# Modulation vectors, their sums, and attention products of a three-layer transformer kernel: two vectors moved beside the expert query projection, a six-slot ring, wider products

**Trace summary.** How to read it: one execution, slowest core, us unless ns; L and a number is a source line. 1 busy time by engine, 2 the same in 40 slices (tenths; PEclk the granted TensorE clock), 3 DMA queues, 4 the chain that set the end, 5 groups by cost and what they waited for, 6 DMA issues and landing times.

```text
span 1751.1 us, 32585 instructions
## 1 busy us (share of the span) xinstructions
PE 1689.7 (96%) x11345; PEld 1499.2 (86%) x11350; DVE 1217.0 (69%) x2234; ACT 916.3 (52%) x1748; POOL 555.4 (32%) x224
## 2 busy tenths in 40 slices
PE   6998999999999998999999999998999999799998
PEld 3976899999999997888888878966799999589997
DVE  5366429599529983877777758769588877656666
ACT  3454554545469983555555454257544445564443
POOL 0960568989875554000000006301300005120000
PEclk9998999999999999999999999888999999999999
DMA  8954455555543335988888654353477764045653
GB/s 332 320 197 130 163 172 185 180 180 180 182 166 109 120 108 196 333 289 290 289 289 291 195 176 135 108 204 121 157 260 279 275 219 144 25 123 190 184 188 108
DMA packets 98427, 341.16 MB, mean 195 GB/s; under 512 B 12147, under 2 KB 16003, under 8 KB 98340
## 3 DMA queue, kind: packets, MB, share of 16 engines
q1 hardware_dynamic: 93988, 336.01, 56.8%
q10 hardware_dynamic: 4352, 4.02, 0.7%
HBM read 337.87 MB, written 1.07 MB: 194 GB/s over the span
## 4 chain that ended last, share of the span: by engine, by line
PE 89%; DVE 4%; ACT 3%; DMA 3%; issue 1%; SPq 0%; DVEq 0%; ACTq 0%
PE banks L625 25%; PE banks L626 25%; PE banks L627 25%; PE banks L938 3%; DMA arena<-in_ada 2%; PE banks L799 1%; PE banks L773 1%; PE banks L812 1%; PE banks L696 1%; DVE arena L1626 1%; DMA ada_ring<-in_ada 1%; PE banks L686 1%; ACT arena L1273 1%; PE banks L669 1%; DVE arena L1733 1%
## 5 line engine op out<-in xcount | busy, mean ns | idle before, releaser
L581 POOL TENSOR_TENSOR weights_low<-ring,weights_high 128x1024 fp32r<-128x1024 f32 x220 | 555.2, 2536 | 990.8 <-DVE ht_low L1701 606.0
L1233 ACT ACTIVATE weights_high<-ring 128x1024 fp32r<-128x1024 f32 x480 | 505.6, 1054 | 474.9 <-PE banks L627 468.8
L625 PE MATMUL banks<-ht_high,weights_high 128*128 128x256 f32 x2008 | 579.5, 289 | 2.6 <-DVE ht_low L1701 2.4
L626 PE MATMUL banks<-ht_low,weights_high 128*128 128x256 f32 x2008 | 568.7, 283 | 0.0
L627 PE MATMUL banks<-ht_high,weights_low 128*128 128x256 f32 x2008 | 568.5, 283 | 0.0
L625 PEld LDWEIGHTS banks<-ht_high,weights_high 128*128 128x128 f32 x2008 | 385.6, 192 | 9.1 <-issue 6.1
L626 PEld LDWEIGHTS banks<-ht_low,weights_high 128*128 128x128 f32 x2008 | 385.8, 192 | 2.9
L627 PEld LDWEIGHTS banks<-ht_high,weights_low 128*128 128x128 f32 x2008 | 385.4, 192 | 0.0
L1681 DVE TENSOR_TENSOR weights_low<-ring,weights_high 128x1024 fp32r<-128x1024 f32 x260 | 317.6, 1223 | 40.6 <-ACT weights_high L1233 35.0
L625 PE MATMUL banks<-weights_high,ga_parts 128*128 128x512 f32 x504 | 197.5, 392 | 5.6 <-DVE ga_parts L1988 5.5
L627 PE MATMUL banks<-weights_high,ga_parts 128*128 128x512 f32 x504 | 196.6, 390 | 0.0
(11 more groups left out here) (273 smaller groups left out, 2321.3 us busy)
## 6 DMA issues: line engine op xcount, KB each, us to landing
ring<-in_stream SPq DMA_DIRECT2D x490, 512.0 KB, 3.6
arena<-in_ada SPq DMA_DIRECT2D x88, 512.0 KB, 4.3
ada_ring<-in_ada SPq DMA_DIRECT2D x56, 512.0 KB, 4.3
arena<-bias_rows ACTq DMA_DIRECT2D x1, 2048.0 KB, 18.9
X<-in_x SPq DMA_DIRECT2D x1, 1024.0 KB, 5.9
out<-X SPq DMA_DIRECT2D x4, 256.0 KB, 2.0
arena<-arena ACTq DMA_DIRECT2D x8, 127.5 KB, 2.9
arena<-in_norm_final SPq DMA_DIRECT2D x1, 512.0 KB, 4.5
```

The source lines that it names most:

```text
L581: pool.tensor_tensor(WL[:, c % SLOTS, :], ring[:, c % SLOTS, :], WH[:, c % HIGHS, :], ALU.subtract)\
L625: pe.matmul(out, wh, xh, start=start, stop=False, **kw)
L626: pe.matmul(out, wh, xl, start=False, stop=False, **kw)
L1233: act.activation(WH[:, c % HIGHS, :], ring[:, c % SLOTS, :], ACT.Copy).then_inc(S["high_ready"], 1)
```

**Old kernel.**

- time, median of 3 runs (lowest, highest): 1753.93 us (1751.85, 1755.33)
- profiled execution: its own time, and its span: 1752.91 us, 1751.1 us
- mean granted TensorE clock: 0.975 of full speed
- TensorE matmul busy: 1689.7 us, 96% of the span
- VectorE busy: 1217.0 us, 69%
- ScalarE busy: 916.3 us, 52%
- GpSimd busy: 555.4 us, 32%
- moved by DMA: 341.16 MB, 195 GB/s
- chain that ended last: 89% TensorE, 4% VectorE, 3% ScalarE, 3% DMA

**Computes.**

```python
def first_block(x, c, w_ada, b_ada, ...):
    mod = jnp.einsum('bd,lde->lbe', jax.nn.silu(c), w_ada) + b_ada[:, None, :]
    sh1, sc1, g1, sh2, sc2, g2 = jnp.split(mod[l], 6, axis=-1)
    h = modulate(rms_norm(x, norm_attn[l]), sh1, sc1)        # h * (1 + scale) + shift
    x = x + g1[:, None, :] * hybrid_mixer(h, w_in[l], w_out[l], rel_bias)
    h = modulate(rms_norm(x, norm_ffn[l]), sh2, sc2)
    x = x + g2[:, None, :] * peer_ffn(h, peer_wq[l], peer_subkeys[l], peer_u[l], peer_v[l])
    return rms_norm(x, norm_final)

def compressed_attention(q, kc, vc):     # kc, vc: 15 compressed tokens for each of 4 key heads
    s = jnp.einsum('bshgd,bnhd->bhgsn', q, kc) * dh ** -0.5
    ...                                  # mask, softmax
    return jnp.einsum('bhgsn,bnhd->bshgd', p, vc), p

def second_block(x, c, ...):
    for i in range(2):                   # layer 0: nsa_mixer, layer 1: swa_sink_mixer
        mod = jax.nn.silu(c) @ ada_w[i] + ada_b[i]
        sh1, sc1, g1, sh2, sc2, g2 = jnp.split(mod, 6, axis=-1)
        h = modulate_2(rms_norm_2(x, norm_g[i, 0]), sh1, sc1)
        y = mixer(h)                     # nsa: three branches (cmp, sel, win), gated and summed
        x = x + (1 + g1)[:, None, :] * rms_norm_2(y, norm_g[i, 1])
        h = modulate_2(rms_norm_2(x, norm_g[i, 2]), sh2, sc2)
        y = squared_relu_mlp(h, mlp_w_up[i], mlp_w_down[i])
        x = x + (1 + g2)[:, None, :] * rms_norm_2(y, norm_g[i, 3])
    return x
```

**Patch.** Vectors 12 and 13 are no longer accumulated during `att2` but during `wq`, through eight slots, and TensorE sums them after the fourteenth output block of `wq`; VectorE now makes the low parts of the `wq` chunks 2 to 15 and of the first four `out2` chunks, which GpSimd made before. During `att1` the two rings of two slots become one of six. At the start of the second layer only vectors 6, 7 and 11 are summed, as columns; vector 8 is summed in two halves during `att2`, and 9 and 10 after `out2`, where 12 and 13 were. In the attentions two heads share a mask or bias product, and where they share a key head also a value product. The compressed steps (`cmp`) take zero-padded keys and values: two heads in one score product, one transpose for four heads, one scaling instruction, two value products. Work areas move in the arena.

```diff
-BY_DVE = [FIRST_CHUNK[name] + i for name, first, n in [("qk1", 0, 2), ("wq", 0, 2), ("v", HIGHS, NKEYS + 2), ("mlp2", 0, 64 + 2),
+BY_DVE = [FIRST_CHUNK[name] + i for name, first, n in [("qk1", 0, 2), ("wq", 0, 16), ("v", HIGHS, NKEYS + 2), ("out2", 0, HIGHS), ("mlp2", 0, 64 + 2),
...
-ADA_MIXER1, ADA_OUT1 = [A_Y, A_Y + D], [A_XN, A_XN + D]
+ADA_QK1 = [A_Y, A_Y + D]
+ADA_WQ = [A_BIAS + i * D for i in range(8)]
+A_ACC_WQ = [A_XN, A_XN + D]
+ADA_ATT1 = [A_REL, A_ACC, A_XN, A_XN + D, A_Y, A_Y + D]
...
-A_ACC2 = [(i + 1) * D for i in range(6)]
-A_ACC3 = {12: A_SPARE, 13: A_WIN + D, 15: A_WIN, 16: A_WIN + D, 14: A_WIN + 2 * D, 17: A_WIN + 3 * D}
-ADA_ORDER = [*range(14), 15, 16, 14, 17]
-
-ADA_ROWS = [A_Y, A_ACC + 5 * D, A_P, A_XN, A_P, A_P, A_P, A_P]
-
-
-ADA_BEFORE = dict(start=0, qk1=DB, mixer1=2 * DB, out1=3 * DB, peer=4 * DB, layer2=5 * DB, mixer2=11 * DB, mlp2=13 * DB)
+A_ACC2 = {v: i * D for i, v in enumerate([8, 9, 10, 6, 7, 11])}
+A_ACC3 = {15: A_WIN, 16: A_WIN + D, 14: A_WIN + 2 * D, 17: A_WIN + 3 * D}
+ADA_ORDER = [*range(5), 12, 13, 5, *A_ACC2, 15, 16, 14, 17]
+
+ADA_ROWS = {0: A_Y, 1: A_ACC + 5 * D, 4: 6 * D}
+
+
+ADA_BEFORE = dict(start=0, qk1=DB, mixer1=2 * DB, out1=3 * DB, wq=4 * DB, peer=6 * DB, layer2=7 * DB, mlp2=13 * DB)
...
-        SUM_BANK = {0: 5, 1: 5, 2: 7, 3: 5, 4: 7, 5: 3, 6: 7, 7: 7, 8: 6}
-        ROW_CALLS = [1, 3, 5]
+        SUM_BANK = {0: 5, 1: 5, 2: 7, 3: 5, 4: 5, 5: 7, 6: 3, 7: 6, 8: 7, 9: 7, 10: 6}
+        ROW_CALLS = [1, 4]
...
+            def load_ada_att1(k):
+                slot = k % len(ADA_ATT1)
+                sp.dma_start(A(ADA_ATT1[slot], D), a["ada"][3 * DB + k]).then_inc(S[f"ada_att1_slot{slot}"], 16)
+            load_chunks(SLOTS + 2 * DB, chunk["out1"] + 4)
+            sp.wait_ge(S["ik_sums"], 2)
+            sp.wait_ge(S["xt_ready"], DB // 2)
+            for k in range(4):
+                load_ada_att1(k)
+            load_chunks(chunk["out1"] + 4, chunk["out1"] + SLOTS)
+            sp.wait_ge(S["ada_used"], ADA_BEFORE["mixer1"])
+            for k in range(4, 2 * DB):
+                if k >= len(ADA_ATT1):
+                    sp.wait_ge(S["ada_used"], ADA_BEFORE["mixer1"] + k - len(ADA_ATT1) + 1)
+                load_ada_att1(k)
+            def load_ada_wq(k):
+                slot = k % len(ADA_WQ)
+                sp.dma_start(A(ADA_WQ[slot], D), a["ada"][5 * DB + k]).then_inc(S[f"ada_wq_slot{slot}"], 16)
+            sp.wait_ge(S["values_done"], len(att1))
+            for k in range(8):
+                load_ada_wq(k)
+                if k % 2:
+                    load_chunk(chunk["wq"] + k // 2)
+            load_chunks(chunk["wq"] + 4, chunk["wq"] + SLOTS)
+            for k in range(8, 2 * DB):
+                load_chunk(chunk["wq"] + k)
+                sp.wait_ge(S["ada_used"], ADA_BEFORE["wq"] + k - len(ADA_WQ) + 1)
+                load_ada_wq(k)
 
             start, beside = chunk["v"] + 4, chunk["v"] + 12
-            load_chunks(ahead, start)
+            load_chunks(chunk["wq"] + 2 * DB, start)
...
-            for i in range(2 * DB):
-                load_ada(i, ADA_LAYER3, ADA_BEFORE["mixer2"] + i - 1 if i >= 2 else None, 12 * DB + i, "ada3_slot")
-                if 1 <= i <= SLOTS:
-                    load_chunk(chunk["out2"] + i - 1)
+            load_chunks(chunk["out2"], ahead)
...
-            lows(chunk["wq"] + 2, chunk["subkeys"])
...
-                    pe.wait_ge(S["cmp_taken"], 2)
+                    pe.wait_ge(S["cmp_taken"], 6)
                 if kind == "dsa" and g == 2:
                     pe.wait_ge(S["sel_ready"], t + 1)
                 outs = [banks[:, 2 * (n % 2) + j % 2, (j // 2) * T:(j // 2) * T + w] for j in range(4)]
-                for j in range(4):
+                for pair in range(2 if kind == "cmp" else 0):
+                    o = banks[:, 2 * (n % 2) + pair, :].rearrange("p (i c) -> p i c", i=2)[:, :, 0:w]
+                    pe.matmul(o, Q2[:, 2 * g + pair, tile[t]], KCC[:, g, :, :], start=True, stop=False, skip_group_check=True)
+                for j in range(0 if kind == "cmp" else 4):
                     h = 4 * g + j
                     hp = half[h % 2]
                     pe.matmul(outs[j], queries(s, h)[hp, tile[t]], keys(s, h)[hp, 0:w], start=j < 2, stop=False,
...
+                for par in range(2):
+                    o = banks[:, 2 * (n % 2) + par, :].rearrange("p (i c) -> p i c", i=2)[:, :, 0:w]
+                    last = o[:, :, w - P:w] if w >= P else None
+
+                    def mask(m):
+                        return m.unsqueeze(1).to_broadcast([P, 2, m.shape[-1]])
                     if kind in ("moba", "dsa"):
-                        m = pe.matmul(o, flip, BIAS[:, 4 * g + j, T - w:T], start=False, stop=kind == "moba",
+                        first = 4 * g + par
+                        m = pe.matmul(o, flip, BIAS[:, first:first + 3:2, T - w:T], start=False, stop=kind == "moba",
                                       skip_group_check=True)
                     if kind == "dsa":
-                        m = pe.matmul(o, ident_b[:], sel_b[:, t, 0:w], start=False, stop=True, skip_group_check=True)
+                        m = pe.matmul(o, ident_b[:], mask(sel_b[:, t, 0:w]), start=False, stop=True, skip_group_check=True)
                     if kind in ("sel", "win"):
-                        m = pe.matmul(last, ident_b[:], mask_b[:, 0, P:T], start=False, stop=True, skip_group_check=True)
+                        m = pe.matmul(last, ident_b[:], mask(mask_b[:, 0, P:T]), start=False, stop=True, skip_group_check=True)
...
+                if s["kind"] == "cmp":
+                    m = pe.transpose(banks[:, 4, 0:P], PACKED[:, n % 2, :], ident)
+                for j in range(0 if s["kind"] == "cmp" else 4):
                     for kt in range(-(-w // P)):
...
-            def values(s, vals):
+            def values(s, vals, shared):
                 n, t, g, w, u = s["n"], s["t"], s["g"], width(s), s["unit"]
                 pe.wait_ge(S["pt_taken"], n + 1)
                 if s["first"] and u >= 2:
                     pe.wait_ge(S["y_low_ready"], u - 1)
                 kts = -(-w // P)
-                for jj in range(2):
+                if s["kind"] == "cmp":
+                    for pair in range(2):
+                        m = pe.matmul(banks[:, 6 + u % 2, pair * P:(pair + 1) * P], VCC[:, g, pair, :], PT[:, n % 2, 0, 0, :],
+                                      start=False, stop=s["last"], skip_group_check=True)
+                elif shared:
                     for kt in range(kts):
-                        ww = min(P, w - kt * P)
-                        for j in (2 * jj, 2 * jj + 1):
-                            m = pe.matmul(banks[half[j % 2], 6 + u % 2, (j // 2) * P:(j // 2 + 1) * P],
-                                          vals(s, 4 * g + j, kt)[0:ww], PT[0:ww, n % 2, j, kt, :],
-                                          start=s["first"] and j < 2 and kt == 0, stop=s["last"] and kt == kts - 1,
-                                          skip_group_check=True)
+                        for par in range(2):
+                            m = pe.matmul(banks[half[par], 6 + u % 2, 0:T], vals(s, 4 * g, kt), PT[:, n % 2, par::2, kt, :],
+                                          start=s["first"] and kt == 0, stop=s["last"] and kt == kts - 1, skip_group_check=True)
...
+            def summed_wq(m):
+                if m == 13:
+                    pe.wait_ge(S["ada_used"], ADA_BEFORE["peer"])
+                    ada_columns([A(first, D) for first in A_ACC_WQ], 3)
+            product("wq", 16, h_rhs, lambda k: h_ready(1, k), summed_wq)
...
-            layer2_rows = [A(first, D) for first in A_ACC2[2:]]
-
-            def summed_2():
-                pe.wait_ge(S["x_ready"], x_group(1, 1, 1))
-                ada_row_half(layer2_rows, 2, 0)
-                ada_columns([A(first, D) for first in A_ACC2[:2]], 4)
             pe.wait_ge(S["gate_rows_taken"], 2)
-            norm_transpose(2, summed_2)
-            ada_row_half(layer2_rows, 2, 1)
+            norm_transpose(2, lambda: ada_columns([A(A_ACC2[v], D) for v in (6, 7)], 5))
+            ada_columns([A(A_ACC2[11], D)], 6)
             pe.wait_ge(S["rope_loaded"], 16)
-            roped_product("nsa", 16, ROPES2, 0, 2, lambda: ada_turned(4, 5))
+            roped_product("nsa", 16, ROPES2, 0, 2)
...
+            def half_sum(hf):
+                for b in range(4 * hf, 4 * hf + 4):
+                    at = T + b
+                    m = pe.matmul(banks[:, SUM_BANK[7], at:at + 1], A(A_ACC2[8], D)[:, b * P:(b + 1) * P], ones[:, 0:1], start=False, stop=True,
+                                  skip_group_check=True)
+                if hf:
+                    m.then_inc(S["ada_summed"], 1)
...
-            norm_transpose(3, lambda: summed_3(ADA_BEFORE["mlp2"], (12, 13), 6))
-            keep_busy(6, 13 - SUM_BANK[6])
+            norm_transpose(3, lambda: ada_columns([A(A_ACC2[v], D) for v in (9, 10)], 8))
```

(115 more changed lines are left out.)

97 lines of the change are left out of this document (45 added, 52 removed).

**After the run.** The kernel needs nearly the same time, 0.46% less.

The changed kernel takes 1744.35 us (median of 5 runs, 1740.68 to 1745.98), beside 1752.63 us of the kernel before (5 runs): a ratio of 0.9954 with a 95% interval of 0.9936 to 0.9973. It is faster by 8.3 us, where 18 were forecast. The profiled execution took 1745.61 us, its span 1743.5 us.

A forecast was written before the change was run, and what follows sets the result against it. The prediction took the four changed stages to be near TensorE's pace or held by a chain through VectorE. It summed 5 + 4 + 10 + 2 - 3 = 18 us saved, giving 1736 us, range 1722 to 1748.

The forecast's parts named there:

- second attention: Fourteen pieces leave VectorE and score, transpose, value and mask products shrink; 10 us off its 80.0 us.
- start of the second layer: The 3.60 us row product between the transpose halves, its second half and the rows' turning go; about 4 us saved.
- first attention: Of two waits for modulation pieces in the chain, 4.84 and 4.51 us, about 5 of 9.4 us saved.
- query projection: Takes sixteen pieces and fourteen more low parts beside its 47.0 us, VectorE busy 1.4; costs 3 us.
- the ring: In the first attention, six slots let modulation pieces arrive ahead; about 5 us saved, VectorE work staying.
- the wait ahead of the residual: Second layer: the wait for the last pieces goes, worth 2 us, the output product ending about the same time.
- VectorE would lose over 20 us: In the second attention, VectorE, busy 66.0 us, loses over 20 us, 17.9 us of it from fourteen pieces.
- TensorE loses about 8 us: In the second attention, fewer score instructions and transposes and smaller value and mask products cut TensorE by about 8 us.
- the strongest way to a slower kernel: Second attention: clock falls from 0.83 to 0.5, products take 25 us longer, near 1771 us; slower by over 0.2%: 0.05.
- transfers and VectorE would keep up: In the query projection, sixteen pieces and fourteen more low parts fit, and transfers are expected to keep up.
- one two-vector sum on TensorE, 3 us: In the query projection, the cost of taking in the pieces: one two-vector sum on TensorE, 3 us.

**Why the prediction missed, and what the runs showed.**

**The outcome.** The kernel went from 1752.6 to 1744.4 us. The main cause is the second attention, 7.5 us shorter, mostly since sixteen pieces left VectorE there: with fifteen piece-sized instructions put back on VectorE alone, the stage went from 84.2 to 90.0 us and the kernel to 1754.5 us. The start of the second layer gave 4.1 us, since TensorE lost row products from the path, and the first attention 3.4. The gain stopped at 8.3 us because the query projection, which took the pieces in, got 6.0 us longer. The 18 us that were forecast shrank to 8.3 mostly in two terms, 3 us too little charged for the query projection and 2.5 us too much expected of the second attention; the ring and the wait ahead of the residual gave 1.6 and about 1 us less than expected.

**Second attention: 10 us expected, 7.5 measured (91.7 to 84.2 us).** That VectorE would lose over 20 us was right (69.3 to 47.5 us). The step that failed is "TensorE loses about 8 us": halved products were priced at half the time, and the work saved was taken for time saved. TensorE's busy time did fall by 8.2 us (83.1 to 74.9), but that it fits is luck, as part of it is the granted clock. At the same clock of 0.94 one execution with all products as before and one with the new products (the changed kernel with its sum beside the query projection cut in three) show what the merging does; window, us, busy us of TensorE, weight load, VectorE, ScalarE, GpSimd, clock, DMA share, GB/s:

```profile
1136.70:1221.50 84.80, 78.09 (x791) 56.99 (x789) 50.27 (x178) 61.59 (x235) 0.00 (x0) 0.94 0.20 73
```

```profile
1137.30:1220.70 83.40, 74.04 (x559) 49.52 (x558) 47.44 (x155) 61.12 (x239) 0.00 (x0) 0.94 0.20 74
```

The merged products take 4.1 us off TensorE's busy time, half of what was forecast, and 2.7 us of that come back as waiting (6.7 to 9.4 us), so the stage gains 1.4. The waiting stands ahead of the compressed scores; the group with old and with new products in these two executions:

```profile
L789 PE MATMUL banks<-arena 64*128 64x15 f32 x64 | 5.2, 271 | 1.7 <-ACT arena L1297 0.9 <-ACT arena L1572 0.7
```

```profile
L790 PE MATMUL banks<-arena 128*128 128x30 f32 x32 | 5.7, 305 | 4.5 <-ACT arena L1599 2.4 <-ACT arena L1316 2.0
```

L1599 copies the compressed values to their padded places, four copies on ScalarE where one had been (L1572); the wait for them went from 0.7 to 2.4 us. Fewer instructions did not mean less time for the products either. Groups of the changed kernel in that stage, from 1148 us on (line, engine, shapes, count, busy us, mean ns, idle before):

```profile
L837 PE MATMUL banks<-arena 128*128 128x128 f32 x32 | 5.6, 297 | 0.4 <-ACT arena L1329 0.4
...
L789 PE MATMUL banks<-arena 128*128 128x30 f32 x32 | 5.6, 302 | 4.6 <-ACT arena L1597 2.4 <-ACT arena L1314 2.0
...
L808 PE MATMUL banks<-mask_b,ident_b 128*128 128x256 bf16 x28 | 5.5, 278 | 0.0
...
L821 PE MATMUL banks<-const,arena 128*128 128x128 f32 x8 | 2.6, 322 | 0.0
...
L1314 ACT ACTIVATE arena<-banks,negmax 128x15 f32<-128x15 f32 x32 | 8.3, 286 | 0.0
```

The masks of the kernel before, from 1150 us on:

```profile
L783 PE MATMUL banks<-mask_b,ident_b 128*128 128x128 bf16 x56 | 6.0, 234 | 0.0
```

The compressed scores went from 64 instructions to 32 and from 5.8 us to 5.6; the compressed values (L837) in the whole stage from 64 to 32 and from 5.7 us to 5.6; the masks from 56 to 28 and from 6.0 us to 5.5; only the transposes won clearly, 5.3 us to 2.6. With all products as before and the pieces gone, the stage took 84.8 and 88.2 us in two executions, against 84.2 in both of the changed kernel. With the new products and fifteen piece-sized instructions put back on VectorE it took 90.0 us, and the kernel 1754.5 us beside 1755.5 us of the kernel before on the same chip. So the pieces are the main cause here, and the products are worth less: 1.4 us at the same clock, 0.6 to 4.0 us over all pairs of traces, and 3 to 4 us of the whole kernel by the medians (1748.3 and 1747.2 us with old products).

One more part of the gain comes from neither. In the kernel before, GpSimd made four low parts for the output product near the end of this stage, and during the first of them four scalings of 15 columns took 2.61 us on VectorE, where four later ones took 0.64:

```profile
1213.91 2.37 POOL L581 TENSOR_TENSOR weights_low<-ring,weights_high 128x1024 fp32r<-128x1024 f32 x1 [95.32 <-ACT weights_high L1233]
```

```profile
1214.11 2.61 DVE L1733 TENSOR_SCALAR arena<-arena,rsum 128x15 f32<-128x15 f32 x4
```

```profile
1216.77 1.03 PE L799 MATMUL banks<-const,arena 128*15 128x128 f32 x4 [2.53 <-DVE arena L1733]
```

TensorE waited 2.53 us for them, its longest wait of the stage. During the next two low parts one multiplication of 128x4 on VectorE took 1.31 and one 1.78 us, where the other 22 took 0.16 to 0.17, and each ended within 0.1 us of the low part. In the changed kernel VectorE makes these low parts, and TensorE's waits for VectorE in the stage come to 0.7 us. No run put them back alone, so their share of the 7.5 us is not shown; by this wait it can be 2 us or so, an estimate.

ScalarE could not follow either: its 61.4 us in the stage are what they were (62.0), and the 32 exponentials of 15 columns still cost 8.3 us. The Trainium skill, "ScalarE: Activation LUTs", section "What ACT_TABLE_LOAD costs", gives an activation with a per-partition bias about 280 ns and 0.833 ns for each column. An estimate by that page is 292 ns for 15 columns and 493 ns for 256; the trace has 286 and 479.

**The clock went the other way.** The forecast named as the strongest way to a slower kernel that sparser products pull the granted clock down in the second attention. It rose, from 0.85 to 0.92. TensorE waited about as long as before (8.6 and 9.3 us), so the 7.5 us are busy time, and part of it is the clock: the same instructions with the old products took 84.8 us at 0.94 and 88.2 us at 0.88. Going by these two, 0.06 of the clock is 3.4 us, so 0.07 is about 4 us of the 7.5, an estimate. In the six executions without piece work on VectorE in that stage the clock was 0.92 to 0.96 with the new products (four executions) and 0.88 and 0.94 with the old; in the two with piece work it was 0.85 and 0.89. As it was 0.88 once without piece work, whether the pieces lower the clock is not shown. Between the two executions with old products half clock went from 2 x 0.06 x 84.8 = 10.2 us to 2 x 0.12 x 88.2 = 21.2 us for 3.4 us, about 0.3 us for each, in a stage that also waits for other engines. The Trainium skill, "TensorE: Matmul & The Clock Gate", section "Terms", puts the penalty of half clock at half the time spent in it. The trace shows less here.

**Query projection: 3 us expected, 6.0 measured (46.7 to 52.7 us).** That transfers and VectorE would keep up was right: VectorE was busy 37.4 us, and TensorE waited 0.6 us for its last piece. The failed step is "one two-vector sum on TensorE, 3 us": the term held the sum alone, and even that too small. The trace of the kernel before has such a sum of two vectors just ahead of the query projection:

```profile
191.64 3.63 PE L696 MATMUL banks<-const,arena 128*128 128x1 f32 x32
```

In the changed kernel the 32 one-column instructions (16 products) took 3.6 us in one run, and to these came the wait of 0.6 us and 1.4 us of half clock: the clock fell to half for 3.4 us behind the run, and 16 weight products started 0.21 us apart instead of 0.12. That is 5.7 of the 6.0 us. With the sum cut in three, weight products between the parts, the clock stayed at 1.00, the stage took 50.2 us, and from its first product to the first one of the experts it was 2.4 us shorter (54.3 to 51.9 us). Of these 1.4 are the half clock, and about 0.9 the last part of the sum, 8 instructions, which then stood behind the last weight product, where TensorE waits for ScalarE in any case. So one run in that place cost 2.4 us, and 3.6 us (51.9 against 48.4 in the kernel before) are left as the price of the move.

**First attention: 5 us expected, 3.4 measured (48.1 to 44.7 us).** The two waits for pieces, 4.84 and 4.51 us, did leave the chain. The pieces themselves stand there now: VectorE is busy 32.5 us, as before (32.8), and its pieces are 20% of that stage's chain, where they were 13%. With the old products and the new ring the stage took 45.0 and 43.8 us, so this is the ring's gain; the two small rings were not put back alone.

**Start of the second layer: 4 us expected and 4.1 measured (17.6 to 12.5 us, and 1.0 given back behind).** Here the mechanism and the size were right; in a second execution it was 4.8 us (17.6 to 11.5, and 1.3 given back). With the row products alone put back the stage took 17.8 us, and the kernel 1748.1 us.

**The wait ahead of the residual: 2 us expected, 1 or less measured.** The stretch between output product and MLP went from 10.8 to 9.2 us in one execution and to 10.6 in another, and the output product got 0.7 us longer (25.3 to 26.0). The failed step is that the wait for the last pieces, 5.79 us of transfer in the chain before, is time to be won: TensorE had the output product to do meanwhile, and its idle time behind it went only from 0.42 to 0.17 us. The rest goes with the granted clock of the stretch, 0.73 before, 1.00 in the execution of 9.2 us and 0.72 in that of 10.6.

**What stays open.** Putting the pieces' work back cost 10 us by the medians and 5.8 us in the second attention of its one profiled execution, which was 4 us shorter than its median; where those 4 us lie was not seen. Nor was it seen where the products' 3 to 4 us by the medians lie beyond the 1.4 us of the second attention. The parts measured one by one do not add up to the whole to better than a few microseconds: those named here come to 10 us, the medians to 8.3.

**What to carry to other kernels.**

A long elementwise instruction on an engine with idle time (VectorE was busy 69.3 of 91.7 us) can still lengthen a stage whose steps pass through that engine in turn; look for a stage where it is nearly idle, and price there what the move brings along, above all on the engine that sets the pace. Do not price merged products by their count: at the same clock half as many score products of 30 columns took 5.7 us where those of 15 columns took 5.2; only the transposes, a quarter as many, took clearly less; and the padding that the merging needs brought a wait of its own. A sum by one-column products was better cut up between dense products than issued in one run, by 2.4 us.

**What was not expected of the hardware.**

A run of 3.6 us of one-column products, with TensorE busy all the time, was followed by 3.4 us at half clock; three shorter runs of the same products with dense products between them were not, though the wait of 0.63 us ahead of the first was the same. With all products as before and the pieces gone, the same kernel's second attention differed by 3.4 us from one execution to another, with a granted clock of 0.94 and 0.88 and equal instructions: as much as the whole gain of the six-slot ring. And a multiplication of 128x4 on VectorE, 0.16 us elsewhere in the stage, took 1.31 and 1.78 us when a low part was under way on GpSimd.
